# Expert tokens gathered and put back in two rounded parts, two experts at a time

## The edit

The normalised activations, the expert output and the 0/1 matrices are now kept as rounded parts, so that gather and put-back are two rounded products each in place of one full-fp32 product. Two experts are gathered at a time (moving size 256 columns in place of 128), in four quarters laid into steps 3, 4 and 5 of every second expert; the norm's gain is applied when the gathered rows are rounded. The gates are no longer in the put-back matrix but are applied in the addition to `h`. ScalarE and VectorE take the gathered rows as 128x128 pieces, and VectorE makes a low part of each expert output. Around it: the sum of squares ahead of the router is taken before the last split of the activations, the per-token factor is not applied to the router's logits, and the gates are worked out after the first 0/1 matrices. Elsewhere: the first weight unit is loaded, split and used in halves (the small constants are loaded before `h`), more warming products are issued at the start, and two products of the last shared projection change places with transposes of the queries.

```diff
+FILLS = [(), (), (), (0,), (1,), (2, 3), ()]
...
+        def gathered(e):
+
+            slot = e % 3
+            if slot == 2:
+                return t_hi[:, :, SLOTS:2 * SLOTS], t_lo[:, :, SLOTS:2 * SLOTS]
+            tok = slice(slot * SLOTS, (slot + 1) * SLOTS)
+            return x_hi[:, :, tok], x_lo[:, :, tok]
+
+        def gather_bank(m, f):
+
+            return Y[:, 3 - (f if m == 0 else f % 2), :]
+
+        def turned_gather(m, f, i, half):
+
+            c = i * 2 * SLOTS + half * SLOTS
+            return gather_bank(m, f)[:, c:c + SLOTS]
+
+        def gathered_no(m, f, half):
+
+            return half * 4 + f + 1 if m == 0 else 8 * m + 2 * f + half + 1
+
+        def expert_tokens_no(e):
+
+            return 4 * (e + 1) if e < 2 else 8 * (e // 2) + 8
...
+            half = slice(0, UNIT // 2)
+            sp.dma_start(raw[:, 0, half], w_first[0, :, half]).then_inc(s_half, 16)
+            half = slice(UNIT // 2, UNIT)
+            sp.dma_start(raw[:, 0, half], w_first[0, :, half]).then_inc(loaded[0], 16)
+            for u in range(1, N_FIRST):
...
-            split_moved("nM", x_hi, gains(G_M), ("bo", 2), ("bo", 3), ("bo", 3))
+            ahead(("bo", 2))
+            split_rows("nM", x_hi, gains(G_M), groups=2)
+            ahead(("bo", 3))
+            split_rows("nM", x_hi, gains(G_M), start=2)
             root("M", NT)
+            for t in range(NT):
+                act.activation(xr_hi[:, t, :], h[:, t, :], ACT.Copy, scale=late("M", t)).then_inc(xr_rounded, 1)
...
-            def gather_hi(e, b, n):
+            def gather_hi(m, f, half, n):
 
                 act.wait_ge(e_gath, n)
-                act.activation(x_hi[:, 4 * b:4 * b + 4, tokens(e)], Y[:, 3 - b, :].rearrange("p (k n) -> p k n", k=4),
-                               ACT.Copy).then_inc(e_ghi, 1)
+                dest = gathered(2 * m + half)[0]
+                for i in range(2):
+                    k = 2 * f + i
+                    last = act.activation(dest[:, k, :], turned_gather(m, f, i, half), ACT.Copy,
+                                          scale=sml[:, G_M + k:G_M + k + 1])
+                last.then_inc(e_ghi, 1)
 
             def output():
 
                 for n in range(2):
-                    last = act.activation(ye[:, n * BANK:(n + 1) * BANK], Y[:, n, :], ACT.Copy)
-                last.then_inc(e_y, 1)
+                    last = act.activation(ye_hi[:, n * BANK:(n + 1) * BANK], Y[:, n, :], ACT.Copy)
+                last.then_inc(e_yhi, 1)
...
-            add_and_split(("bo", 2), ("bo", 3), ("bo", 3), "nM", gains(G_M))
+            ahead(("bo", 2))
+            dve.wait_ge(y_tile, sums_no("bo"))
+            add_tile(0).then_inc(h_done, 1)
+            split_rows("nM", x_hi, x_lo, gains(G_M), groups=2)
+            dve.wait_ge(unit_used, used(("bo", 3)))
+            add_tile(1).then_inc(h_done, 1)
+            ahead(("bo", 3))
             after_h("B")
-            row_scale(h, "M")
+            square_sums(h, lambda t: (gu, pr)[t][:, :, :].rearrange("p t n -> p (t n)"))
+            split_rows("nM", x_hi, x_lo, gains(G_M), start=2)
+            row_factors("M")
+            dve.memset(comb.bitcast(F32), 0.0).then_inc(e_comb, 1)
             dve.wait_ge(rs_ready, rs_no("M"))
-            dve.wait_ge(s_gm, 16)
-            for t in range(NT):
-                last = dve.scalar_tensor_tensor(xr[:, t, :], h[:, t, :], late("M", t), gm_b, ALU.mult, ALU.mult)
-            last.then_inc(xr_ready, 1)
...
+            def dispatch(m):
+
+                for t in range(NT):
+                    for half in range(2):
+                        e = 2 * m + half
+                        last = dve.tensor_scalar(disp[m % 2][:, t, half * SLOTS:(half + 1) * SLOTS], iota,
+                                                 place[:, t, e:e + 1], None, ALU.is_equal)
+                last.then_inc(e_disp, 1)
...
+            for t in range(NT):
+                dve.wait_ge(xr_rounded, t + 1)
+                dve.scalar_tensor_tensor(xr_lo[:, t, :], h[:, t, :], late("M", t), xr_hi[:, t, :].bitcast(F32),
+                                         ALU.mult, ALU.subtract).then_inc(xr_split, 1)
...
-            def dispatch(e):
-
-                for t in range(NT):
-                    col = place[:, t, e:e + 1]
-                    dve.tensor_scalar(disp[:, t, :], iota, col, None, ALU.is_equal)
-                    last = dve.tensor_scalar(dispg[:, t, :], iota, col, gates[:, t, e:e + 1], ALU.is_equal, ALU.mult)
-                last.then_inc(e_disp, 1)
...
-            def gather_lo(e, b, n):
+            def gather_lo(m, f, half, n):
+
                 dve.wait_ge(e_ghi, n)
-                dve.tensor_tensor(x_lo[:, 4 * b:4 * b + 4, tokens(e)], Y[:, 3 - b, :].rearrange("p (k n) -> p k n", k=4),
-                                  x_hi[:, 4 * b:4 * b + 4, tokens(e)].bitcast(F32), ALU.subtract).then_inc(e_glo, 1)
-
-            def put_back(j, n, banks):
+                rounded, dest = gathered(2 * m + half)
+                for i in range(2):
+                    k = 2 * f + i
+                    last = dve.scalar_tensor_tensor(dest[:, k, :], turned_gather(m, f, i, half),
+                                                    sml[:, G_M + k:G_M + k + 1], rounded[:, k, :].bitcast(F32),
+                                                    ALU.mult, ALU.subtract)
+                last.then_inc(e_glo, 1)
+
+            def output_lo(n):
+
+                dve.wait_ge(e_yhi, n)
+                for b in range(2):
+                    c = slice(b * BANK, (b + 1) * BANK)
+                    last = dve.tensor_tensor(ye_lo[:, c], Y[:, b, :], ye_hi[:, c].bitcast(F32), ALU.subtract)
+                last.then_inc(e_y, 1)
+
+            def add_gated(e, j, bank):
+
+                hs = h[:, j // 2, j % 2 * BANK:(j % 2 + 1) * BANK]
+                return dve.scalar_tensor_tensor(hs, bank, gates[:, j // 2, e:e + 1], hs, ALU.mult, ALU.add)
+
+            def put_back(e, j, n, banks):
 
                 dve.wait_ge(e_scat, n)
-                hs = h[:, j // 2, j % 2 * BANK:(j % 2 + 1) * BANK]
-                dve.tensor_tensor(hs, hs, banks[j], ALU.add).then_inc(e_add, 1)
+                add_gated(e, j, banks[j]).then_inc(e_add, 1)
...
+                    if s == 1 and e >= 1:
+                        e_ahead(EU["up", g, 0])
+                        output_lo(n0 + (e + 1))
+                    if s == 0 and e % 2 == 1 and e + 1 < N_EXP:
+                        dispatch((e + 1) // 2)
...
-            keep_warm(6)
+            keep_warm(9)
             pe.wait_ge(s_const, 32)
             x_rows = lambda t: pe.wait_ge(s_x[t], 16)
             turn_first("nA", h, x_rows)
-            keep_warm(12)
+            keep_warm(18)
...
+            pe.wait_ge(proj_out, proj(("bi", 1)))
+            up_unit(("kv", 3), 0, pair(0), x_hi, x_lo)
             pe.wait_ge(v_ready, NT + 2)
             turn_heads("qT", q_t, range(2))
-            pe.wait_ge(proj_out, proj(("bi", 1)))
-            up_unit(("kv", 3), 0, pair(0), x_hi, x_lo)
+            pe.wait_ge(lo_ready, used(("kv", 3, 1)))
+            up_tile(("kv", 3), 1, 0, pair(0), x_hi, x_lo)
             turn_heads("qT", q_t, range(2, 4))
-            up_unit(("kv", 3), 1, pair(0), x_hi, x_lo)
+            up_tile(("kv", 3), 1, 1, pair(0), x_hi, x_lo).then_inc(unit_used, 1)
...
-            pe.wait_ge(xr_ready, xr_no("M"))
-
-            def gather(b, disp_no):
-
-                pe.wait_ge(e_disp, disp_no)
-                for q in range(4):
-                    kc = 4 * b + q
+            pe.wait_ge(xr_split, NT)
+
+            def gather(m, f):
+
+                for i in range(2):
+                    bank = gather_bank(m, f)[:, i * 2 * SLOTS:(i + 1) * 2 * SLOTS]
+                    c = slice((2 * f + i) * P, (2 * f + i + 1) * P)
                     for t in range(NT):
-                        last = pe.matmul(Y[:, 3 - b, q * SLOTS:(q + 1) * SLOTS], xr[:, t, kc * P:(kc + 1) * P], disp[:, t, :],
-                                         start=t == 0, stop=t == NT - 1)
+                        pe.matmul(bank, xr_hi[:, t, c], disp[m % 2][:, t, :], start=t == 0, stop=False)
+                        last = pe.matmul(bank, xr_lo[:, t, c], disp[m % 2][:, t, :], start=False, stop=t == NT - 1)
                 last.then_inc(e_gath, 1)
 
             def put_back(j, bank):
 
                 t, n = j // 2, j % 2
-                pe.matmul(bank, comb[:, t * P:(t + 1) * P], ye[:, n * BANK:(n + 1) * BANK],
-                          start=True, stop=True).then_inc(e_scat, 1)
+                c = slice(n * BANK, (n + 1) * BANK)
+                pe.matmul(bank, comb[:, t * P:(t + 1) * P], ye_hi[:, c], start=True, stop=False)
+                pe.matmul(bank, comb[:, t * P:(t + 1) * P], ye_lo[:, c], start=False, stop=True).then_inc(e_scat, 1)
...
+                    for f in FILLS[s] if e % 2 == 1 and e + 1 < N_EXP else ():
+                        m = (e + 1) // 2
+                        if f == 0:
```

(135 more changed lines are left out.)

55 lines of the change are left out of this document (26 added, 29 removed).

## The computation

```python
def moe_swiglu(x, w_router, w_in, w_out):
    """Top-2 of 8 SwiGLU experts, softmax over the selected logits (Mixtral)."""
    logits = (xt @ w_router).astype(jnp.float32)
    top_v, top_i = lax.top_k(logits, TOP_K)
    top_w = jax.nn.softmax(top_v, axis=-1)
    gates = jnp.sum(jax.nn.one_hot(top_i, N_EXPERTS, dtype=jnp.float32) * top_w[..., None], axis=1)
    y = jnp.zeros_like(xt)
    for e in range(N_EXPERTS):
        y = y + gates[:, e:e + 1].astype(xt.dtype) * swiglu(xt, w_in[e], w_out[e])
...
            h = h + moe_swiglu(rms_norm(h, m_norm_g[j]), m_w_router[j], m_w_in[j], m_w_out[j])
```

## Baseline

| | before |
|---|---|
| time, median of 3 | 2441.77 us |
| profiled execution: time, span | 2445.46 us, 2443.7 us |
| TensorE matmul busy | 2385.3 us (98%) |
| VectorE busy | 1703.7 us (70%) |
| ScalarE busy | 1411.4 us (58%) |
| chain that ended last | PE 91%, DVE 6%, ACT 2%, issue 1% |
| 600 to 680 us: PE busy, granted clock | 75.89 of 80 us, 0.94 |
| 680 to 780 us: PE, DVE, ACT busy | 100.00, 86.81, 72.08 us |
| first weight unit landed, first product with it | 9.16 us, 13.48 us |
| `w_lo` subtraction of a unit, mean | 2.29 us |
| `w_hi` rounding of a unit, mean | 1.92 us |
| VectorE subtraction 128x512 out of PSUM, mean | 0.684 us |
| ScalarE rounding 128x512 out of PSUM, mean | 0.593 us |
| VectorE mask 128x128 without and with the gate, mean | 0.279, 0.341 us |

### Profiler output for the unedited kernel

How to read it: one execution, slowest core, us unless ns; L and a number is a source line. 1 busy time by engine, 2 the same in 40 slices (tenths; PEclk the granted TensorE clock), 3 DMA queues, 4 the chain that set the end, 5 groups by cost and what they waited for, 6 DMA issues and landing times.

```text
span 2443.7 us, 28430 instructions
## 1 busy us (share of the span) xinstructions
PE 2385.3 (98%) x11304; PEld 1971.9 (81%) x11304; DVE 1703.7 (70%) x1497; ACT 1411.4 (58%) x1353; POOL 13.8 (1%) x16
## 2 busy tenths in 40 slices
PE   8999999997999999999999999989999999999998
PEld 7788888896788888888888888867878888787887
DVE  6655555845888888888888888866466556646655
ACT  5444444664677777777776777754645445564442
POOL 1000000000000000000000000000000000000000
PEclk9999999998999999999999999999999999999999
DMA  7455554533899999989999999944335554434552
GB/s 273 146 181 172 194 186 171 171 105 147 321 351 355 352 358 343 371 340 363 343 365 353 355 352 354 361 166 177 128 113 183 187 188 174 176 118 146 190 189 104
DMA packets 81747, 587.86 MB, mean 241 GB/s; under 512 B 9248, under 2 KB 9392, under 8 KB 10960
## 3 DMA queue, kind: packets, MB, share of 16 engines
q1 hardware_dynamic: 80752, 582.11, 64.2%
q0 software_dynamic: 864, 3.93, 0.5%
HBM read 584.94 MB, written 1.05 MB: 240 GB/s over the span
## 4 chain that ended last, share of the span: by engine, by line
PE 91%; DVE 6%; ACT 2%; issue 1%; DMA 0%; SPq 0%; DVEq 0%; ACTq 0%
PE U L1532 14%; PE U L1534 14%; PE U L1533 14%; PE Y L1532 13%; PE Y L1534 13%; PE Y L1533 13%; DVE w_lo L960 2%; PE T L1776 1%; PE Y L1908 1%; PE Y L1915 1%; PE Y L1746 1%; PE T L1987 1%; PE T L1671 1%; ACT w_hi L613 1%; PE U L1762 1%
## 5 line engine op out<-in xcount | busy, mean ns | idle before, releaser
L960 DVE TENSOR_TENSOR w_lo<-raw,w_hi 128x2048 fp32r<-128x2048 f32 x215 | 491.3, 2290 | 237.7 <-ACT w_hi L613 237.6
L1532 PE MATMUL U<-w_hi,x_hi 128*128 128x512 f32 x1536 | 604.1, 393 | 11.6 <-DVE w_lo L960 6.2
L1534 PE MATMUL U<-w_lo,x_hi 128*128 128x512 f32 x1536 | 600.3, 391 | 0.0
L1533 PE MATMUL U<-w_hi,x_lo 128*128 128x512 f32 x1536 | 599.8, 390 | 0.0
L613 ACT ACTIVATE w_hi<-raw 128x2048 fp32r<-128x2048 f32 x215 | 411.4, 1920 | 243.7 <-PE Y L1534 118.0
L1348 DVE TENSOR_TENSOR w_lo<-arena,w_hi 128x2048 fp32r<-128x2048 f32 x192 | 438.7, 2292 | 76.5 <-ACT w_hi L848 76.5
L848 ACT ACTIVATE w_hi<-arena 128x2048 fp32r<-128x2048 f32 x192 | 368.0, 1917 | 118.7 <-PE U L1534 69.6
L1532 PE MATMUL Y<-w_hi,t_hi 128*128 128x512 f32 x1000 | 398.1, 398 | 3.2 <-DVE t_lo L1369 1.8
L1534 PE MATMUL Y<-w_lo,t_hi 128*128 128x512 f32 x1000 | 391.1, 391 | 0.0
L1533 PE MATMUL Y<-w_hi,t_lo 128*128 128x512 f32 x1000 | 390.2, 390 | 0.0
L1348 DVE TENSOR_TENSOR w_lo<-raw,w_hi 128x2048 fp32r<-128x2048 f32 x144 | 329.3, 2292 | 51.5 <-ACT w_hi L848 51.4
(11 more groups left out here) (236 smaller groups left out, 1740.2 us busy)
## 6 DMA issues: line engine op xcount, KB each, us to landing
arena<-in_w_expert SPq DMA_DIRECT2D x192, 1024.0 KB, 5.6
raw<-in_w_expert SPq DMA_DIRECT2D x144, 1024.0 KB, 5.6
raw<-in_w_layer SPq DMA_DIRECT2D x126, 1024.0 KB, 4.8
raw<-in_w_first SPq DMA_DIRECT2D x89, 1024.0 KB, 4.9
arena<-in_mem SPq DMA_DIRECT2D x2, 1024.0 KB, 4.8
arena<-in_gv POOLq DMA_DIRECT2D x1, 1536.0 KB, 10.7
h<-in_x SPq DMA_DIRECT2D x2, 512.0 KB, 5.8
out<-xr SPq DMA_DIRECT2D x2, 512.0 KB, 2.6
```

Source lines behind the costliest of these rows:

```text
L960: dve.tensor_tensor(w_lo[:, s, :], raw[:, s, :], w_hi[:, s, :].bitcast(F32), ALU.subtract).then_inc(lo_ready, 1)
L1532: pe.matmul(acc, a_hi, b_hi, start=first, stop=False)
L1533: pe.matmul(acc, a_lo, b_hi, start=False, stop=False)
L1534: return pe.matmul(acc, a_hi, b_lo, start=False, stop=last)
```

## On the chip

Change in run time: -1.4%.

The kernel after the change takes 2409.3 us (median of 4 runs, 2407.76 to 2410.37) against 2442.11 us before: a ratio of 0.9863, 95% interval 0.985 to 0.9876, 32.8 us less. The profiled execution took 2409.41 us, its span is 2407.6 us; the spans of the two profiles lie 36.1 us apart because the profiled execution of before was 3.4 us above its median.

The account below looks back on a forecast made before the run. TensorE was taken to bound the experts, busy without a gap. Savings of 26 (gather, put-back), 5 (router), 3 and 1 (start, transposes), less 2 (first pair) and 4 (waits), made about 29 us less: 2413 us, range 2402 to 2429.

Parts of the forecast that it names:

- gather and put-back: In the experts, TensorE's time for these products falls 3.2 us per expert, about 26 us for eight.
- the router's chain: Ahead of the experts, squares move beside TensorE's work and writing normalised rows leaves the chain: 5 us less.
- given back at the first pair of gathers: Ahead of the experts, two experts' rows are rounded before the ring of three units has filled: 2 us lost.
- start and transposes: Halved first load brings 2 to 3 us, exchanged query transposes about 1 us.
- waits for VectorE: In the experts, VectorE gains net 2 us per expert at a fixed place; 4 us of TensorE waits allowed in all.
- The strongest way to be slower: Experts' added VectorE and ScalarE work, about 52 us, falls wholly into TensorE's waits: 2460 us; chance of slower 0.05.

## Afterwards

### Why the prediction was right

The forecast was 2413 us (2402 to 2429); 2409.3 us was measured, against 2442.1 us before. Its sum was 26 us less for gather and put-back, 5 less for the router's chain, 2 given back at the first pair of gathers, 4 less for start and transposes, and 4 given back as waits for VectorE.

**The main cause: less time on TensorE for gather and put-back, in a stretch where TensorE hardly ever waits.** With both products put back to full fp32 and all else kept, the kernel took 2432.45 us, 23.2 us more than after the change; with the put-back alone 2421.96 us (12.7 us more), with the gather alone 2420.3 us (11.0 us more). The forecast had 26 us for this, from the distance between starts: 3.42 to 1.84 us for an expert's put-back, 3.56 to 1.9 us for its gather. The trace after has 1.84 us (two times 0.92 us) and 1.9 us (3.8 us per pair). The loop from the first product of expert 0 to the last transposes became 26.7 us shorter: sixteen put-back steps give 12.9 us, the gathers 13.6 us (seven of 3.6 us before, three pairs of 3.8 us after, one expert's gather having moved ahead of the loop). Steps with neither product kept their length to 0.03 us from expert 0's step 3 on. The Trainium skill, "FP8 and Floating Point Precision", section "TensorE Precision Notes", says that true fp32 makes four passes through the array; at 512 columns the trace agrees: 0.86 us for a full-fp32 product (four records in 1.71 us, two records to a product) against 0.23 us for a rounded one, 3.8 times as long.

**The gain of the gather hangs on its width, which the forecast took for granted.** It priced the 256-column product at half of the 512-column one, 0.12 us, which is what was measured. But a rounded product of 128 columns takes 0.11 us too: with the gather's products cut in two the kernel took 2426.41 us, 17.1 us more than with 256 columns. Inside the loop a pair's gather then cost 7.0 us, as much as two gathers before the change (7.2 us) and as a full-fp32 gather of two experts (6.9 us). By the traces 9.9 us of the loss lie there; the rest lies ahead of the loop, where TensorE ran at 1.2 GHz throughout, and in its second step, where it did so in part. A full-fp32 product of 128 columns, as before the change, is two records of 0.11 us; two rounded products of 128 columns are two of 0.11 us again. At 256 columns a rounded product carries twice the columns for nearly the same time.

**The router's chain: right in size, by the traces alone.** The forecast had 5 us less and 2 us given back by the first pair of gathers. From the transposes ahead of the router to the first gather it went from 24.5 to 20.2 us, 4.3 us less. The first pair's gather takes 6.8 us for two experts (591.56 to 598.4 us), since most of it runs at the lower clock, where before one expert's took 6.7 us. Of the give-back 0.3 us fell ahead of the first product of expert 0 and 1.6 us in the step behind it (15.64 in place of 14.06 us), where VectorE makes the low part of the second expert's rows (2.15 us) between low parts of the weights that TensorE waits for. No run puts this chain back by itself.

**The start and the exchanged transposes: somewhat over-priced.** Forecast were 4 us. With start and transposes put back as before the kernel took 2411.9 us, 2.6 us more, and its trace was 2.5 us later at the first attention scores. The traces of before and after differ by 4.3 us there, since the start, as it stood before, came out differently in two executions: the first products ran at 1.2 GHz until 18.8 us in the trace of before, until about 16.2 us with the start put back, and not at all after the change.

**The step that was mis-sized: 4 us of TensorE waits for VectorE's added work.** They came to 1.6 us: none from 640 to 1560 us, 0.26 us at the first pair of gathers, and 1.3 us at the end of the experts, where the last put-back's wait grew from 1.25 to 2.58 us. That is most of the 4 us by which the time came out below the forecast. The two traces also hold luck that the forecast did not price: that of before lost 1.6 us in expert 0's step 1 to a fall of the clock that the one after did not have, behind the same wait of 2.22 us. Whether the other executions of before lost it too is not shown. VectorE rose from 87 to 91% busy in a stretch of 100 us. The fear behind the 4 us was sound, and only the side of the edge was wrong: with VectorE's low part of each output made a second time (1.2 us more per expert) each of seven steps grew by 1.07 us and the kernel took 2417.91 us. The margin at that place was about 0.1 us. The strongest way to be slower that the forecast named, some 52 us of added work on VectorE and ScalarE falling wholly into waits, was priced too high to begin with: their busy times rose by 14.5 and 6.5 us in the whole kernel, 21 us together.

What stays open: why these products take 0.11 us at the least. It is not the columns moved, since the router's rounded products of only 16 columns take as long, eight in 0.89 us in the TensorE timeline of the kernel after:

```profile
575.50 1.03 PE L2011 MATMUL U<-wf,x_hi 128*128 128x16 f32 x8 [0.35 <-DVE x_lo L1067]
576.39 1.04 PE L2011 MATMUL U<-wf,x_lo 128*128 128x16 f32 x8
```

All of these load weights of their own. The Trainium skill, "TensorE: Matmul & The Clock Gate", section "LDWEIGHTS (loading the stationary operand)", gives the load of 128 columns of weights as 128/1.2 ns, 107 ns. The spacing of 0.11 us at the upper clock agrees with it; at the lower clock products of 16 and of 128 columns start 0.21 us apart, twice that figure. No run here loads weights once for several products, so the cause is not shown.

### What to carry to other kernels

Price a product by the distance between starts at its own width, and ask whether it is wide enough to pay for itself: here splitting a 128-column full-fp32 product into two rounded ones gained next to nothing (7.0 against 7.2 us for two experts), and only two experts side by side made it pay. Where one engine is busy without a gap, a change of its work can be summed step by step and the sum holds (26 us forecast, 26.5 us by the steps); what can spoil it is the second engine's fixed places in its order, and its busy share (91% here) doesn't tell the margin there. Making the added operation twice does: it cost 1.07 of 1.2 us.

### What was not expected of the hardware

A rounded product with 128x128 weights of its own takes 0.11 us at the upper clock whether it moves 16 or 128 columns, 0.12 us at 256 and 0.23 us at 512. At the lower clock 128 and 256 columns both take 0.21 us, so the first pair's gather, cut to 128 columns, cost twice as long there as well (13.7 us in place of 6.8 us, all 64 products at that spacing).

VectorE was 91% busy from 780 to 880 us, with TensorE not waiting once from 640 to 1560 us, and had about 0.1 us of room at the place where the low part of the output stands.
